# Reading inner values and weights back on ScalarE's DMA queue

## What was changed

The reads of inner values (`read_hidden`) and of weights (`read_weights`) leave SyncE's program and are issued in ScalarE's. ScalarE first splits the first five tiles of the second table, then waits for the last stores, issues the first reads, and rounds. Later reads follow `round_part(i + 1)` in the loop. SyncE's program issues the tiles of the second table alone.

```diff
@@ scalar_program, peer
+            def read_hidden(p):
+                if p >= 4:
+                    scalar.wait_ge(*after("weighed", name, AT_ONCE * (p - 4) + AT_ONCE - 1))
+                scalar.wait_ge(*after("stored", "act", name, p))
+                said = events.note(f"act_loaded{p % 4}", 16, ("loaded", "act", name, p))
+                scalar.dma_start(b.hidden[p % 4], b.act_dram[p]).then_inc(said[0], 16)
+
+            def read_weights(c):
+                if c >= 2:
+                    scalar.wait_ge(*after("weighed", name, FIRST_KEYS * (c - 1) - 1))
+                said = events.note(f"weights_loaded{c % 2}", 16, ("loaded", "weights", name, c))
+                scalar.dma_start(b.weighed[c % 2], b.weight_dram[:, :, c * FIRST_KEYS:(c + 1) * FIRST_KEYS, :]
+                                 .rearrange("g p k t -> p g k t")).then_inc(said[0], 16)
+
+            feed(section, PEER_K)
+            for g in range(2):
+                scalar.wait_ge(*after("stored", "weights", name, b.T // STORED - 2 + g))
+            read_weights(0)
+            for p in range(4):
+                read_hidden(p)
+            read_weights(1)
             round_part(0)
             for i in range(PEER_K):
                 feed(section, PEER_K + i)
                 if i + 1 < PEER_K:
                     round_part(i + 1)
+
+                if i % 2 == 0 and i // 2 + 4 < PEER_K // AT_ONCE:
+                    read_hidden(i // 2 + 4)
+                if i >= 6 and i % 8 == 6 and (i + 10) // 8 < PEER_K // FIRST_KEYS:
+                    read_weights((i + 10) // 8)
...
@@ sync_program
-        def read_back(name, i):
-
-            if i == SPLITS:
-                for g in range(2):
-                    sync.wait_ge(*after("stored", "weights", name, pe[name].T // STORED - 2 + g))
-                read_weights(name, 0)
-                for p in range(4):
-                    read_hidden(name, p)
-                read_weights(name, 1)
-            if i >= 9 and i % 2:
-                read_hidden(name, (i - 9) // 2 + 4)
-            if i >= 15 and i % 8 == 7 and (i - 15) // 8 + 2 < PEER_K // FIRST_KEYS:
-                read_weights(name, (i - 15) // 8 + 2)
...
-            if tile[0] == "v":
-                read_back(tile[1], tile[2])
```

## The program it belongs to

```python
def peer(h, w_pq, sub_keys, u_tab, v_tab):
    ...
    w = jax.nn.softmax(best_s, axis=-1)
    ...
        u = jnp.take(u_tab, ec, axis=0)
        act = jax.nn.gelu(jnp.einsum('cd,ced->ce', hc, u), approximate=False)
        v = jnp.take(v_tab, ec, axis=0)
        return jnp.einsum('ce,ced->cd', (act * wc).astype(h.dtype), v)
```

## The kernel as it stood

| what | value |
|---|---|
| median of three runs | 4130.2 us |
| the profiled execution | 4133.93 us |
| its span | 4132.6 us |
| TensorE matmul busy | 3739.3 us (90%) |
| VectorE busy | 2938.2 us (71%) |
| ScalarE busy | 1716.4 us (42%) |
| moved by DMA | 897.02 MB, mean 217 GB/s |
| chain that ended last | PE 63%, DVE 26%, DMA 5%, ACT 4% |
| second table of `both0` | about 2484 to 3010 us |
| second table of `x1` | about 3734 to 4090 us |

### Profiler output for the unedited kernel

The page is one execution under the profiler, slowest core; times in us unless marked ns, Lnnn a source line. Parts: engine busy times, 40 slices in busy tenths (PEclk is TensorE's granted clock), DMA queues, the critical chain, the costliest instruction groups (busy, mean ns, idle before and its releaser), DMA issues.

```text
span 4132.6 us, 54345 instructions
## 1 busy us (share of the span) xinstructions
PE 3739.3 (90%) x20193; PEld 3089.6 (75%) x20193; DVE 2938.2 (71%) x4781; ACT 1716.4 (42%) x2499; POOL 580.2 (14%) x574
## 2 busy tenths in 40 slices
PE   7799998887899799789999998999989699999997
PEld 4568876446788675679989996877767699997776
DVE  3446982124569876559999987899987599956665
ACT  2235762122457622233345462333332345654443
POOL 0000000000000035001222223444415001110000
PEclk9899999776899998899999999999989899999999
DMA  5376965431779510126778799999940267778885
GB/s 182 97 262 200 363 246 162 143 102 38 250 235 362 205 48 3 41 87 197 233 239 279 255 326 360 380 382 389 388 165 29 87 217 237 259 249 279 266 273 166
DMA packets 377799, 897.02 MB, mean 217 GB/s; under 512 B 32928, under 2 KB 172752, under 8 KB 372160
## 3 DMA queue, kind: packets, MB, share of 16 engines
q1 hardware_dynamic: 319424, 664.65, 47.5%
q0 software_dynamic: 54944, 224.81, 15.2%
q10 hardware_dynamic: 3168, 4.07, 0.3%
HBM read 808.49 MB, written 84.93 MB: 216 GB/s over the span
## 4 chain that ended last, share of the span: by engine, by line
PE 63%; DVE 26%; DMA 5%; ACT 4%; issue 2%; ACTq 0%; DVEq 0%; POOLq 0%
PE bank L703 50%; DVE split_lo L1393 8%; PE bank L806 5%; DMA weight<-in_peer_v 4%; ACT split_hi L2352 2%; PE bank L1176 2%; PE bank L760 2%; DVE arena L2216 2%; DVE arena L2108 1%; DVE rounded L2272 1%; PE bank L769 1%; DVE arena L2102 1%; DVE arena L2104 1%; DVE arena L2221 1%; DVE arena L2182 1%
## 5 line engine op out<-in xcount | busy, mean ns | idle before, releaser
L1393 DVE TENSOR_TENSOR split_lo<-weight,split_hi 128x1024 fp32r<-128x1024 f32 x718 | 864.8, 1214 | 358.9 <-ACT split_hi L2352 356.0
L703 PE MATMUL bank<-split_hi,rounded 128*128 128x512 f32 x3200 | 1028.9, 395 | 33.6 <-DVE rounded L2272 27.4
L2352 ACT ACTIVATE split_hi<-weight 128x1024 fp32r<-128x1024 f32 x718 | 747.8, 1051 | 643.6 <-PE bank L703 576.5
L703 PE MATMUL bank<-x_cols_hi,split_hi 128*128 128x256 f32 (+2 forms) x2400 | 766.7, 319 | 28.8 <-DVE x_cols_lo L1908 10.4
L703 PEld LDWEIGHTS bank<-split_hi,rounded 128*128 128x128 f32 x3200 | 603.7, 189 | 204.1 <-DVE rounded L2272 70.8
L703 PE MATMUL bank<-x_cols_lo,split_hi 128*128 128x256 f32 (+2 forms) x2400 | 755.6, 315 | 0.0
L703 PE MATMUL bank<-x_cols_hi,split_lo 128*128 128x256 f32 (+2 forms) x2400 | 755.4, 315 | 0.0
L703 PE MATMUL bank<-split_lo,rounded 128*128 128x512 f32 x1600 | 626.6, 392 | 0.0
L703 PEld LDWEIGHTS bank<-x_cols_hi,split_hi 128*128 128x128 f32 x2400 | 466.2, 194 | 38.8 <-DVE x_cols_lo L1908 10.8
L703 PE MATMUL bank<-split_hi,x_cols_hi 128*128 128x512 f32 (+4 forms) x1296 | 454.3, 351 | 36.6 <-DVE x_cols_lo L1908 11.2
L703 PEld LDWEIGHTS bank<-x_cols_lo,split_hi 128*128 128x128 f32 x2400 | 465.4, 194 | 5.4 <-issue 0.2
(11 more groups left out here) (344 smaller groups left out, 4296.6 us busy)
## 6 DMA issues: line engine op xcount, KB each, us to landing
weight<-in_peer_u_t SPq DMA_DIRECT2D x256, 512.0 KB, 4.2
weight<-in_peer_v SPq DMA_DIRECT2D x256, 512.0 KB, 7.5
arena<-in_moe_gate_up SPq DMA_DIRECT2D x196, 512.0 KB, 5.3
weight<-in_w_mod SPq DMA_DIRECT2D x96, 512.0 KB, 4.5
arena<-in_moe_w_down SPq DMA_DIRECT2D x88, 512.0 KB, 5.6
weight<-in_moe_gate_up SPq DMA_DIRECT2D x60, 512.0 KB, 5.3
act_both<-arena POOLq DMA_DIRECT2D x64, 384.0 KB, 5.8
weights_both<-arena POOLq DMA_DIRECT2D x24, 1024.0 KB, 8.6
```

The lines of the kernel that those rows point to most:

```text
L703: said = tensor.matmul(o, lhsT, rhs, start=(first and i == 0), stop=(last and i == len(pairs) - 1))
L1393: vector.tensor_tensor(lo, w, hi.bitcast(F32), ALU.subtract).then_inc(*V.mark(("split", tile)))
L2352: scalar.activation(parts_of(tile)[0], shaped(weight_of(tile), tiles[i][1]), ACT.Copy).then_inc(*S.mark(("split_hi", tile)))
```

## Measured

Slower: a run takes 1.7% more time than it did.

The changed kernel takes 4195.2 us (median of four runs, 4194.46 to 4203.83) against 4128.36 us before (median of four runs, one more than the three of the table above): ratio 1.0166, 95% interval 1.0148 to 1.0183, some 67 us slower. The profiled execution took 4203.83 us, the slowest of the four, 9 us above the median; its span is 4202.5 us.

The account below looks back on a forecast made before the run. The prediction took DMA engines to bound both0's second table and the loop TensorE, split_hi, split_lo, rounded to bound x1's. It summed 4130 - 10 + 8 + a few for both0's start to about 4132 us, range 4112 to 4148.

Parts of the forecast that it names:

- the later reads cost ScalarE under half a microsecond per key, inside its idle time before each split: 0: Loop over the second table: issuing later reads on ScalarE fits its idle time before each split, adding 0 us.
- 10 us were to come back from 56 us of waits for tiles: Second table of both0: ScalarE's tile waits shrink by 10 us, 6 from steady waits and 4 at the start.
- a lack of bandwidth: Second table of both0: with DMA engines already full, most of ScalarE's 56 us of tile waits is missing bandwidth.
- DMA engines alone bound the stretch: Second table of both0: SyncE's queue and gathers take 57.3% and 45.2% of the sixteen DMA engines, at 377 GB/s.
- the late first reads: Start of x1's second table: first reads issued behind the fifth split delay VectorE's first product, costing 8 us.
- the late start: Start of both0's second table: first reads come about 12 us later, traded against the vanished first wait for a tile.
- The strongest way to the other side: Faster case: both0's 56 us were queue order, not bandwidth; both0 gives 25 us, kernel 4113 us; chance of faster 0.3.

## Afterwards

### Why the prediction was wrong

The main cause of the measured outcome, 67 us slower, is that ScalarE is held while it issues a DMA behind a large one in its own queue. In the loop over the second table of `both0`, 13 reads of inner values, each following a 1.5 MB read of weights, held ScalarE 93 us together, where a plain issue takes 0.33 us. ScalarE makes the high part of the tile (split_hi) and rounds the product for every key, so VectorE and TensorE stood behind it, and the second table of `both0` took 618.4 us instead of 557.9. TensorE stood idle in 46.3 of the 60.5 us; the other 14.2 are matmuls that took longer, at a mean granted clock of 0.94 of full speed and not 0.98. Three runs that keep the same bytes on the same queue and the same start show it: with the read that follows the weights issued two keys later, the holds fell to 44 us and the kernel to 4158.3 us; with that read directly behind the weights they rose to 118 us and the kernel to 4245.8 us; with every read of weights cut in halves four keys apart they fell to 41 us and the kernel to 4154.7 us. With the weights back on SyncE's queue and only the small reads on ScalarE's, no issue on ScalarE's took over 0.44 us and the kernel took 4141.5 us. That the large reads are slower beside another queue does not explain this: they landed in 21.4 us in the changed kernel, later (28.5 us) in the kernel that was 37 us faster, and sooner (14.2 us) in the one that was 51 us slower.

Point by point:

- The step that failed is "the later reads cost ScalarE under half a microsecond per key, inside its idle time before each split: 0". It took for every read what most take, 0.33 us. What counts is the issue behind a large read, and the trace of before had it: in the loop of `both0` each of the 14 tiles issued next after a read of weights held SyncE for 5.3 to 14.3 us, without stopping any work there, as SyncE computes nothing. The change moved these holds to an engine that does: 0 was forecast, `both0` lost 60 us over its second table, and 56 of them returned when the large reads left ScalarE's queue.
- In `both0` 10 us were to come back from 56 us of waits for tiles, most of which was put down to a lack of bandwidth. The reason was wrong: with the weights on another queue the waits vanished altogether, with the same bytes to move, and tiles landed in 6.9 us and not 12.0; with the small reads alone moved, 50.5 us of waits stayed. They came from the order in SyncE's queue: before the change every wait of more than 1.1 us in the loop ended 7 to 9 us after a tile issue that was held behind the weights. What that was worth is not shown, as every kernel without these waits paid for something else. With the matmuls as they are it was at most 25.5 us, all the time that TensorE was idle in this stretch before. That DMA engines alone bound the stretch was too narrow a view as well: TensorE was busy 532 of its 558 us.
- In `x1` the late first reads were to cost 8 us. Measured 9.7 us over its second table, and the run with the first reads back on SyncE's queue took them away (369.5 against 380.6 us). This was right, in size and in reason; a hold of 4.0 us behind the first weights is a part of it that was not foreseen.
- In `both0` the late start was to trade against the first wait for a tile. It did: with the first reads early again ScalarE waited 17.5 us for a tile and the stretch took 619.7 us against 618.4. The delay itself was larger than the 12 us set for it: the first rounding came 18.4 us after the last GELU, 1.4 us before the change; by the ninth rounding 7.3 us of it were left.
- The strongest way to the other side, that the 56 us were order in one queue and tiles in time would give 25 us, had the reason right and the outcome wrong: the order was the cause of the waits, and the holds on ScalarE cost more than anything that tiles in time could give.
- What was not thought of either: a large read on a queue of its own can come too late. With the weights alone on ScalarE's queue, and nobody held in the steady loop, they landed in 27.3 us and not 18.0, at worst in 45.0, VectorE waited 42.9 us for them, and the kernel took 4170.3 us. This is shown for that kernel. In the changed kernel VectorE waited for no read of weights. No run has both kinds of reads on ScalarE's queue and no hold, so what is left of the 60 us without holds stays open.

### What to carry to other kernels

The price of moving a DMA to a computing engine is not the median of its issue but the longest issue, and that depends on what stands ahead of it in the same queue. Look for it in the trace of before, on the engine that issues now, right behind the large transfers: here it stood there with up to 14.3 us. Small reads alone did not hold ScalarE, though the kernel still lost 10 us, 7 of them in `x1`, where the first reads start late. A large read that another follows soon belongs on an engine that computes nothing; cut in halves, or followed later, it still cost 23 to 24 us here. Waits of one engine for a DMA are not the time to be won: 56 us of them stood in a stretch where TensorE was idle for 25.5 us.

### What the runs showed of the hardware

- An issue on ScalarE's queue took 0.33 to 0.44 us when no large read had been issued there, and up to 12.8 us behind 1.5 MB in 3072 rows of 512 B. While it lasted ScalarE started no activation, but for the one that stands before it in the program, in its first 0.4 us. SyncE's queue did the same: before the change tiles behind such a read took 5.3 to 14.3 us to issue.
- The hold goes by the queue and not by the core: with the large reads on ScalarE's queue no issue on SyncE's took over 0.43 us in `both0`, and with them on SyncE's none on ScalarE's took over 0.44, while tiles on SyncE's took up to 14.0.
- Behind 1 MB in 2048 rows the hold on ScalarE's queue was 2.2 to 4.5 us if the read followed at once, and did not appear in the steady loop two keys (6 us) later.
- The Trainium skill, "DMA: Bandwidth & Descriptors", section "Issuing engines are not separate DMA queues", says that starting DMAs on several engines saves only the time of initiating them, "usually small relative to the DMA itself", since all run on the same sixteen engines. That a second queue adds no speed agrees with these runs: with the weights alone on ScalarE's queue tiles landed in 8.0 us for 12.0, but weights in 27.3 for 18.0, and the kernel was 39 us slower. That an initiation is small does not hold here: 13 of them took 93 us of a computing engine, 7 us each, where these reads land in 6.8 us at the median.
- The end of a hold is not at a fixed time after the large read: 17 to 18 us behind it a pair of reads passed at once in one place and took over 7 us in another, while a read directly behind was let through after 5.4 us in one place and 11.6 in another. What fills and frees the queue (rows, bytes or transfers outstanding) was not isolated.
